# Attention stage of a hybrid decoder: another order of weight splits, another engine for the second block's normalisation, other places for the top-k rounds

**Profile.** One profiled execution on the slowest core, in us unless ns is written; L12 is line 12 of the kernel. 1 busy time (PEld: TensorE's weight loads), 2 busy tenths in 40 slices (PEclk: granted clock), 3 DMA queues, 4 the chain that ended last, 5 costly groups with the idle time before them and its releaser, 6 DMA issues.

```text
span 2008.8 us, 23599 instructions
## 1 busy us (share of the span) xinstructions
PE 1976.7 (98%) x9272; PEld 1636.6 (81%) x9272; DVE 1354.1 (67%) x1690; ACT 844.0 (42%) x1145; POOL 251.9 (13%) x187
## 2 busy tenths in 40 slices
PE   8999999999999999999999999999998899999998
PEld 7788888877878788888888888888887888888886
DVE  7999944433534446999944799994368559998732
ACT  5555632232222223555632545562157345455520
POOL 0000012010010141000012000002146540000031
PEclk9999999999999999999999999999999999999999
DMA  4233123312222232233122324222222014322221
GB/s 168 84 116 136 58 101 103 114 66 105 78 80 84 83 106 84 84 121 131 58 101 72 126 104 148 84 78 97 94 93 76 1 43 146 105 85 99 98 93 68
DMA packets 69721, 189.49 MB, mean 94 GB/s; under 512 B 4016, under 2 KB 12208, under 8 KB 64496
## 3 DMA queue, kind: packets, MB, share of 16 engines
q1 hardware_dynamic: 69376, 187.25, 26.7%
q0 software_dynamic: 240, 0.79, 0.2%
HBM read 185.92 MB, written 2.10 MB: 94 GB/s over the span
## 4 chain that ended last, share of the span: by engine, by line
PE 89%; DVE 7%; issue 2%; ACT 2%; DMA 0%; POOL 0%; SPq 0%; DVEq 0%; ACTq 0%; POOLq 0%
PE bank L1952 13%; PE bank L1954 13%; PE bank L1953 13%; PE bank L1960 13%; PE bank L1962 13%; PE bank L1961 13%; PE bank L1966 2%; PE bank L1968 2%; PE bank L1967 2%; PE bank L2176 2%; PE bank L2059 2%; DVE part_lo L1290 1%; PE bank L2166 1%; PE bank L2365 1%; PE bank L2310 1%
## 5 line engine op out<-in xcount | busy, mean ns | idle before, releaser
L848 ACT ACTIVATE part_hi<-quad_w 128x1024 fp32r<-128x1024 f32 x280 | 293.1, 1063 | 278.2 <-PE bank L1962 200.3
L1290 DVE TENSOR_TENSOR part_lo<-quad_w,part_hi 128x1024 fp32r<-128x1024 f32 x280 | 329.8, 1216 | 25.8 <-ACT part_hi L848 25.5
L1952 PE MATMUL bank<-gated_hi,out_hi 128*128 128x512 f32 x704 | 274.7, 390 | 0.0
L1954 PE MATMUL bank<-gated_hi,out_lo 128*128 128x512 f32 x704 | 274.0, 389 | 0.0
L1953 PE MATMUL bank<-gated_lo,out_hi 128*128 128x512 f32 x704 | 273.9, 389 | 0.0
L1960 PE MATMUL bank<-part_hi,s_hi 128*128 128x512 f32 x640 | 252.5, 394 | 2.9 <-DVE part_lo L1290 2.9
L1962 PE MATMUL bank<-part_hi,s_lo 128*128 128x512 f32 x640 | 249.4, 390 | 0.0
L1961 PE MATMUL bank<-part_lo,s_hi 128*128 128x512 f32 x640 | 249.1, 389 | 0.0
L1960 PE MATMUL bank<-part_hi,xn_hi 128*128 128x512 f32 x608 | 238.0, 391 | 4.7 <-DVE part_lo L1290 4.5
L1962 PE MATMUL bank<-part_hi,xn_lo 128*128 128x512 f32 x608 | 237.4, 390 | 0.0
L1961 PE MATMUL bank<-part_lo,xn_hi 128*128 128x512 f32 x608 | 237.3, 390 | 0.0
(11 more groups left out here) (239 smaller groups left out, 3339.6 us busy)
## 6 DMA issues: line engine op xcount, KB each, us to landing
quad_w<-w_ffn_in SPq DMA_DIRECT2D x80, 1024.0 KB, 7.4
out_raw<-w_ffn_out SPq DMA_DIRECT2D x64, 704.0 KB, 4.1
w_raw<-w_ret_in SPq DMA_DIRECT2D x24, 1024.0 KB, 4.8
rest_raw<-w_ffn_in SPq DMA_DIRECT2D x32, 256.0 KB, 5.0
w_raw<-w_ret_out SPq DMA_DIRECT2D x8, 1024.0 KB, 4.8
w_raw<-w_dsa SPq DMA_DIRECT2D x7, 1024.0 KB, 4.9
x_res<-x_in SPq DMA_DIRECT2D x8, 256.0 KB, 6.1
out<-x_res SPq DMA_DIRECT2D x8, 256.0 KB, 2.2
```

Of the source, the lines that this page charges most:

```text
L848: nc.scalar.activation(in_four(part_hi[part_slot(h)]), source, copy).then_inc(part_hi_made, 1)
L1290: nc.vector.tensor_tensor(in_four(part_lo[part_slot(h)]), source, in_four(part_hi[part_slot(h)]).bitcast(FP32), ALU.subtract)\
L1952: mm(to, w_hi_of[:, at:at + width], hi, start=start, stop=False)
L1954: return mm(to, w_lo_of[:, at:at + width], hi, start=False, stop=stop)
```

**Old kernel.**

| what | value |
|---|---|
| time, median of 3 | 2009.61 us |
| profiled execution: its own time, its span | 2010.59 us, 2008.8 us |
| busy share: TensorE, VectorE, ScalarE, GpSimd | 98%, 67%, 42%, 13% |
| TensorE's share of the chain that ended last | 89% |
| TensorE busy in 1540 to 1560 us (steps 0 to 11) | 14.86 of 20 us, granted clock 0.91 |
| TensorE busy in 1560 to 1580 us (steps 11 to 18) | 15.77 of 20 us, granted clock 0.91 |
| TensorE busy in 1580 to 1600 us and in 1600 to 1620 us | 20.00 of 20 us each, clock 1.00 |
| granted clock in 1545 to 1550 us; in 1570 to 1580 us | 0.66; 0.83 |
| VectorE, last block: find 8; strike out 8 (two instructions) | 0.69 us; 0.09 + 0.68 us |
| VectorE centres the index key, 4 instructions from 1469.02 us | 5.07 us |
| GpSimd makes the low part of w_uq, from 1468.93 us | 4.61 us |

**Task.**

```python
c_q, c_kv, k_idx, w_idx = split(h @ w_in)            # ranks 256, 256, 64, 8
c_q, c_kv, k_idx = rmsnorm(c_q), rmsnorm(c_kv), layernorm(k_idx)
# for each of 4 blocks of 128 queries:
    q_idx = (cq_b @ w_qidx).reshape(B, 128, 8, 64)
    score = einsum('btsh,bth->bts', relu(q_idx . k_idx) * 64 ** -0.5, w_b)
    sel   = top_k(where(causal, score, -inf), 128)
    q     = cq_b @ w_uq
    p     = softmax(where(selected, q . (c_kv @ w_uk) * 128 ** -0.5, -inf))
    o     = p . (c_kv @ w_uv)
return concat(o) @ w_out
```

**Change tried.** The unit of weights w_uq moves from place 3 to place 5 in the order of the splits, and GpSimd makes its low part later, and then that of w_uk in one piece. VectorE in place of GpSimd multiplies by the inverse row sum in steps 8 to 15. The 12 rounds of the last block that are spread over the steps stand at steps 16 to 21, two in each. In steps 17 to 24 TensorE makes the transposes and the next logits ahead of the output product. At the end VectorE makes the low parts of the next stage's input two by two.

```diff
-DSA_SIZES = [CHUNKS * IDX_COLS, UNIT, UNIT // 2, UNIT, UNIT // 2, RANK // P * IDX_HEADS * IDX_DIM] \
-    + [UNIT] * (2 + DSA_OUT_UNITS)
+DSA_SIZES = [CHUNKS * IDX_COLS, UNIT, UNIT // 2, UNIT // 2, RANK // P * IDX_HEADS * IDX_DIM] \
+    + [UNIT] * (3 + DSA_OUT_UNITS)
-DSA_SLOTS = (0, 1, 0, 2, 1, 0, 0, 1, 0, 1, 0, 1)
-DSA_FREE = (None, None, 1, 0, 2, 3, 3, 5, 5, 5, 7, 8)
+DSA_SLOTS = (0, 1, 0, 1, 0, 2, 0, 1, 0, 1, 0, 1)
+DSA_FREE = (None, None, 1, 2, 3, 0, 3, 5, 5, 5, 7, 8)
...
-    POOL_STEPS = range(HEADS, 3 * HEADS)
+    POOL_STEPS = range(2 * HEADS, 3 * HEADS)
-    ROUNDS_AT = {8: 1, 11: 1, 14: 1, 16: 1, 17: 2, 18: 2, 19: 2, 20: 2}
+    ROUNDS_AT = {16: 2, 17: 2, 18: 2, 19: 2, 20: 2, 21: 2}
     EARLY_ROUNDS = TOP_K // 8 - sum(ROUNDS_AT.values())
-    CHOICE_STEP = max(ROUNDS_AT) + 1
+    CHOICE_STEP = max(ROUNDS_AT)
...
 # GpSimd
-                split_unit(u0 + 3)
                 inverse_rms_3(0, 1)
                 inverse_rms_3(1, 0)
+                split_unit(u0 + 5)
...
-                        split_half(u0 + 6, 0)
                         pool.wait_ge(weighted, IDX_HEADS)
...
-                        split_half(u0 + 6, 1)
+                        split_unit(u0 + 6)
 # ScalarE
                 split_unit(u0 + 2)
-                split_unit(u0 + 3)
...
-                split_unit(u0 + 4)
+                split_unit(u0 + 3)
...
                 latent_parts(0)
+                split_unit(u0 + 4)
                 split_unit(u0 + 5)
 # VectorE
-                dve.wait_ge(w_lo_made, u0 + 4)
-                split_unit(u0 + 4)
+                split_unit(u0 + 3)
...
-                split_unit(u0 + 5)
+                split_unit(u0 + 4)
...
-                    if i - 1 in ROUNDS_AT:
+                    if i - 1 in ROUNDS_AT and i - 1 != CHOICE_STEP:
                         mark_8(last_block)
...
                     if i == CHOICE_STEP:
+                        mark_8(last_block)
                         choice_to_bias(last_block)
...
-                    if d == 3:
-                        for e in range(4):
-                            stream_lo(s + 1, e)
-                    elif d > 3:
-                        stream_lo(s + 1, d)
+                    for e in {3: (0, 1), 4: (2, 3), 5: (4, 5), 6: (6,), 7: (7,)}.get(d, ()):
+                        stream_lo(s + 1, e)
 # TensorE
                 for i in range(len(STEPS)):
                     d = i - EARLY_OUT
+                    turn_probs(i)
+                    if i + 3 < len(STEPS):
+                        logits(i + 3)
                     if 0 <= d < CHUNKS:
                         if d == 0:
                             pe.wait_ge(o_lo_made, 4)
                         else:
                             pe.wait_ge(early_updated, d)
                         out_products(early_out(), d, early, range(HEADS)).then_inc(early_out_done, 1)
-                    turn_probs(i)
-                    if i + 3 < len(STEPS):
-                        logits(i + 3)
                     if i >= 1:
                         results(i - 1)
```

More of the change, by code:

```diff
@@ L448, in unit_bufs @@
             slot = DSA_SLOTS[n]
-            if n == 3:
+            if n == 5:
                 return uq_raw, uq_hi, uq_lo
@@ L671, in _ @@
                 half, idx = UNIT // 2, DSA_SIZES[0]
-                sources = [w_dsa_idx[:, :idx], w_dsa[0], w_dsa[1][:, :half], w_dsa[2], w_dsa[1][:, half:],
-                           w_dsa_idx[:, idx:]] + [w_dsa[n] for n in range(3, 5 + DSA_OUT_UNITS)]
-                for n, source in enumerate(sources):
+                sources = [w_dsa_idx[:, :idx], w_dsa[0], w_dsa[1][:, :half], w_dsa[1][:, half:],
+                           w_dsa_idx[:, idx:]] + [w_dsa[n] for n in range(2, 5 + DSA_OUT_UNITS)]
+                order = [0, 1, 2, 5, 3, 4] + list(range(6, DSA_UNITS))
+                for n in order:
+                    source = sources[n]
                     if n < 2:
@@ L2253, in key_latents @@
                     if kk == 0:
-                        pe.wait_ge(w_lo_made, u0 + 3 + 2 * half)
+                        pe.wait_ge(w_lo_made, u0 + 3 + half)
                     return latent_products(half, 1, k, kk * RANK)
@@ L2269, in _ @@
                 pe.wait_ge(latent_lo_made, 2)
-                pe.wait_ge(w_lo_made, u0 + 6)
+                pe.wait_ge(w_lo_made, u0 + 5)
                 for m in range(Q_IDX_TILES):
@@ L2316, in _ @@
                     slot = (j // 8 + 1) % 2
-                    if j % 8 == 0 and j > 0:
+                    if j % 8 == 0:
                         pe.wait_ge(w_lo_made, u0 + 6 + j // 8)
```

**Estimate beforehand.** TensorE was taken to bound the stage, so only opening or closing its gaps counts: 8.0 us opened less 5.0 us closed is 3.0 us more, 2012.6 us, range 2006.5 to 2017.0, mostly for half-clock stretches.

**Effect.** The kernel needs nearly the same time, 0.2% more.

The kernel with the change took 2014.34 us (median of 19 runs, 2013.56 to 2016.89), the kernel before 2009.86 us in the same series (19 runs, 2009.36 to 2011.51): 4.5 us more, ratio 1.002 with a 95% interval of 1.0014 to 1.0027. The profiled execution took 2013.56 us with a span of 2011.7 us.

A forecast was written before the change was run, and what follows sets the result against it.

The forecast's parts named there:

- within 0.2%: Whole kernel: time stays within 0.2% of the kernel before, chance 0.47, against faster 0.15 and slower 0.38.
- the gaps: Opening waits of TensorE, 1.2 us at steps 18 to 23, 0.4 us at 24 and 25: 8.0 us more.
- the second block: Steps 8 to 15: VectorE multiplies, rounds at 8, 11 and 14 go, TensorE waits less for GpSimd: 3.5 us back.
- The head: Head of the stage: GpSimd's w_uq split no longer beside VectorE's index-key centring, wait for k_twice goes: 0.9 us back.
- The end: End of the stage: VectorE's low parts are spread, which takes away the wait for x_res: 0.6 us back.
- Step 17: First output product's 1.9 us o_lo wait: transposes and logits now precede it, but step 16 gains a round; counted nothing.
- The way to a faster time: Denser second block and filled step-17 wait keep full clock, gaps at steps 18 to 23 halve: about 2005 us; faster 0.15.

**Why the prediction was right, and which terms were off.**

The forecast was 2012.6 us, 3.0 us more than before; measured were 2014.34 us, 4.5 us more than before. The time moved the way that was forecast, and inside the range of 2006.5 to 2017.0 us. The likeliest single outcome had been "within 0.2%"; the ratio is 1.002, on that border.

That the sum came so near is in part luck. Between the two traces the stage grew by 2.9 us, as forecast, but the gaps cost 10.1 us and not 8.0, the second block gave back 0.6 us less than forecast, and some 1.8 us came back mostly from TensorE's clock, which the sum had at nothing.

**Main cause: shown.** VectorE's program has the early update of a chunk (a part of the output projection, added to x_res) ahead of the next step's reciprocal, and the update waits for TensorE's output product. The change put TensorE's transposes, which need the reciprocal and GpSimd's multiply, straight behind that product and one step's results. So TensorE waited 1.26 us in each of the steps 18 to 21, 1.25 us at 22 and 23, and 0.44 us at 24 and 25. With TensorE's old order put back alone the changed kernel took 2006.97 us, 7.4 us less. With the new order kept and only the update moved behind the reciprocal it took 2005.96 us, 8.4 us less. (The kernel before took 2009.86 us beside the changed kernel and 2010.28 us beside these two; set against it each time, they come to 7.8 and 8.8 us.) With the new order alone in the kernel before it took 2018.2 us, 7.9 us more than before. The parts add up: 7.9 us for the order and 3.3 us less for all the rest are 4.6 us, and 4.5 were measured.

**The size of the gaps (forecast 1.2 us six times and 0.4 us twice, 8.0 us): right in place and length, but they cost 2 us more than their length.** The gaps in the trace add up to 8.4 us. The forecast set 0.7 us of results against a chain of 1.9 us; the results last 0.83 us, and start some 0.2 us ahead of the update (1577.35 and 1577.55 in the trace after), so about 0.7 us of them stand against the chain. From the results of step 16 to the transposes of step 31, with all eight gaps between, the changed kernel needs 10.1 us more. The other 1.7 us, 0.21 us for each gap, are work of TensorE that does not overlap any more. With the update moved, and TensorE's order the same, a step takes 4.52 us (updates at 1572.35 and 1576.87); with the gap of 1.26 us it takes 5.99 us (1571.56 to 1577.55), 1.47 us more. The trace says where: ahead of a gap the results count their full 0.83 us, and without a gap the transposes start 0.67 us after them (1576.67 to 1577.34). TensorE that runs dry pays for its last product in full.

**The second block (forecast 3.5 us back): mis-sized, by 0.6 us.** From the transposes of step 7 to those of step 16 it was 15.61 us and is 12.75 us, 2.9 us less. With only VectorE's multiply in this block and the new places of the top-k rounds put into the kernel before, it is 12.75 us too. The ends of this interval in the trace before, with the first of the waits that have gone, and its start in the trace after:

```profile
1553.09 0.27 PE L2356 MATMUL bank<-identity,dsa_temp 128*128 128x128 f32 x1
1554.76 0.44 PE L2356 MATMUL bank<-identity,dsa_temp 128*128 128x128 f32 x2 [0.75 <-POOL dsa_temp L814]
...
1568.70 0.55 PE L2356 MATMUL bank<-identity,dsa_temp 128*128 128x128 f32 x3 [0.41 <-POOL dsa_temp L814]
```

```profile
1551.31 0.27 PE L2354 MATMUL bank<-identity,dsa_temp 128*128 128x128 f32 x1
```

The forecast took VectorE, ScalarE and TensorE at 1.1 us a step, each fully used. The timeline of the changed kernel shows what was left out, TensorE's two remaining waits in this block:

```profile
1554.20 0.69 DVE L1878 TENSOR_TENSOR o_lo<-bank,o_hi 128x512 fp32r<-128x512 f32 x1 [0.42 <-ACT o_hi L1244]
1554.81 0.15 DVE L1867 RECIPROCAL row_inv<-row_sum 128x1 f32<-128x1 f32 x1
1554.99 0.35 DVE L1873 TENSOR_SCALAR dsa_temp<-dsa_temp,row_inv 128x256 f32<-128x256 f32 x1
```

```profile
1555.40 0.44 PE L2354 MATMUL bank<-identity,dsa_temp 128*128 128x128 f32 x2 [0.88 <-DVE dsa_temp L1873]
...
1560.79 0.44 PE L2354 MATMUL bank<-identity,dsa_temp 128*128 128x128 f32 x2 [0.56 <-DVE dsa_temp L1873]
```

Every fourth step VectorE waits for ScalarE's o_hi and makes o_lo, and only then comes the reciprocal that the transposes need. These 1.4 us are what is left of the block's waits for the multiply, 3.9 us before.

**The head (forecast 0.9 us back): right, and the traces agree with the mechanism named; the split's new place was not tried alone.** Step 0 starts 1.0 us earlier relative to the head of the stage (1.3 less the 0.3 us that the trace was ahead at its start). The line that centres the index key shows why (number of instructions, shortest, median and longest in ns; before, then after):

```profile
L1773 DVE TENSOR_SCALAR k_tok<-k_tok,k_mean x4: 243/244/4578, 1469.0 to 1473.8; 128x64 f32<-128x64 f32 x4
```

```profile
L1775 DVE TENSOR_SCALAR k_tok<-k_tok,k_mean x4: 250/252/254, 1468.7 to 1469.2; 128x64 f32<-128x64 f32 x4
```

One of the four took 4.58 us beside GpSimd's split of 4.61 us, which had started at 1468.93 us, ahead of it, and none does with the split elsewhere. The Trainium skill, "SBUF — State Buffer", section "Who interferes with whom", states that GpSimd and a VectorE instruction in a two-port mode, which tensor_scalar can enter, exclude each other for the whole instruction; by that rule the later one waits out the earlier. The two traces agree, with 4.58 us against 0.25 us.

**The end (forecast 0.6 us back): right.** The wait for x_res is gone, and from the transposes of step 31 to the last update of x_res it is 25.85 us in place of 26.77, 0.9 us less. Head and end together are borne out by two runs: the kernel with the whole change but TensorE's old order took 2006.97 us, and the kernel before with only VectorE's multiply in the second block and the new places of the rounds 2009.02 us, 2.0 us between them, against 1.5 us forecast.

**Step 17 (forecast nothing): right for the waits, wrong for the clock.** From the transposes of step 16 to the results of step 16, which come behind the first output product, it was 9.0 us and is 7.3 us. TensorE's wait of 1.9 us for o_lo, the low part of the attention output, is gone, but a wait of 1.8 us for GpSimd's multiply has come ahead of the transposes of step 17, behind the second round of step 16. The 1.7 us come mostly from TensorE's clock: the first output product took 4.44 us before (1572.25 to 1576.69, granted clock 0.66 in 1572 to 1577 us) and takes 3.16 us now (1568.20 to 1571.36, clock 1.00).

**Not foreseen: the choice at step 21.** Two top-k rounds and the making of the selection bias from them (the choice) in one step make VectorE late. In the kernel before with only VectorE's multiply in the second block and the new places of the rounds, the three early updates around that step take 9.90 us (1587.73 to 1597.63) in place of 9.24 us, and that kernel gains only 1.3 us in all (ratio 0.9994, interval 0.9985 to 1.0003). In the changed kernel itself it costs nothing that the trace shows: the wait at step 22 is 1.25 us, like its neighbours.

**The way to a faster time that the forecast named** had two parts: that the clock keeps its full rate, and that the gaps come out at half their size. The first came true in the profiled execution, and gave 1.3 us in the first output product and most of 0.5 us between the transposes of step 0 and those of step 7 (6.66 us in place of 7.13; clock 1.00 in place of 0.76 in 1547 to 1552 us). The gaps came out at full size.

**What to carry to other kernels.**

When a piece of one engine's program is moved, read the other engines' programs as well: their order was made for the old one. Here it cost 7 to 9 us that TensorE made its transposes behind a product whose update VectorE had queued ahead of the transposes' own input. Moving that one update gave the time back, and with the gains of the other parts the kernel then took 4.3 us less than the kernel before. The price of such a knot can be read from the trace before, as the chain from the end of the product to the end of the input, less what the waiting engine still has to do; here each time that TensorE ran dry cost 0.21 us on top.

**What the runs showed of the hardware.**

TensorE's clock in the attention steps is not the same from kernel to kernel where its work is nearly the same. Windows of 5 us in the kernel before, then in the changed kernel (TensorE's busy time stands first, its clock third from the end):

```profile
1547.00:1552.00 5.00, 4.34 (x25) 3.84 (x23) 3.65 (x21) 3.71 (x17) 0.00 (x0) 0.76 0.38 159
...
1572.00:1577.00 5.00, 4.75 (x27) 4.75 (x28) 2.33 (x6) 0.00 (x0) 0.87 (x1) 0.66 0.00 0
```

```profile
1547.00:1552.00 5.00, 3.70 (x25) 3.15 (x24) 3.75 (x21) 3.68 (x17) 0.00 (x0) 1.00 0.10 41
1572.00:1577.00 5.00, 3.74 (x29) 3.29 (x29) 3.24 (x9) 1.08 (x3) 3.59 (x2) 1.00 0.00 0
```

The first line of each is from the first steps. Both kernels had waited 2.18 us ahead of step 0; in the one trace part of the following stretch was granted the lower of the two levels (1.2 GHz in place of 2.4), in the other none of it. The traces of all four experiments show the lower level in part of that stretch as well (0.76, 0.66, 0.78 and 0.66 on the mean of 1547 to 1552 us). The second line of each is from the first output product (step 17). There the six traces fall in two groups: with TensorE's old order, where TensorE waited 1.9 to 2.2 us for o_lo straight ahead of the product, the clock fell (0.66 in 1572 to 1577 us in the kernel before; 0.67 and 0.66 in 1570 to 1575 us in the changed kernel with the old order put back and in the kernel before with the multiply and the rounds moved), and with the new order it stayed at 1.00 (the changed kernel, the one with the update moved, the one with the order alone), although TensorE had waited 1.8 us ahead of the transposes of step 17 in two of these three. It is one trace of each kernel, and the cause was not tried. The gaps of 1.26 us at steps 18 to 23, one in each 6 us, never lowered it. Why the profiled execution of the changed kernel was spared in the first steps was not tried; over its 19 executions the mean clock goes from 0.995 in the slowest (2016.89 us) to 0.998 in the fastest (2013.56 us).
